# The last slice of an expert block's h is turned in the middle of the down products before it

### Which function is being tuned?

```python
def swiglu(h, w1, w3, w2):
    return (jax.nn.silu(h @ w1) * (h @ w3)) @ w2

def moe_swiglu(h, router, w1, w3, w2):
    ...
    xb = h_ext[slot_tok].reshape(n_blocks, MOE_BLOCK, D)      # blocks of 128 tokens, D = 1024

    def expert_block(args):
        xblk, e = args
        return swiglu(xblk, w1[e], w3[e], w2[e])              # inner width 3584

    yb = lax.map(expert_block, (xb, block_expert)).reshape(P, D)
    ...
```

### Which lines change?

The four transposes of slice 6 move on TensorE from after the 24 down products of slice 5 to between the 12th and the 13th. On ScalarE and VectorE the two halves of the turned slice move ahead of the last weight unit of that group of four, from behind it.

```diff
                 def down(s):
                     pe.wait_ge(heT_ready, n * NS + s + 1)
                     for j in range(JC):
+                        if s == NS - 2 and j == JC // 2:
+                            turn_h(NS - 1)
                         down_part(s, j, 0)
                         down_part(s, j, 1).then_inc(unit_done if j < JC - 1 else down_done, 1)
...
                     if s > 0:
                         down(s - 1)
-                turn_h(NS - 1)
                 if type(n) is not int or n < NBLK - 1:
                     turn_x(n + 1)
                 down_last()
...
                         if kind == "w3" and u == 0 and s > 0:
                             turn(s - 1)
+                        if (kind, s) == ("w2", NS - 2) and u == 2:
+                            turn(NS - 1)
...
                     if (kind, s) == ("w2", NS - 2):
-                        turn(NS - 1)
                         high(BLOCK_UNITS - 1)
...
                         if kind == "w3" and u == 0 and s > 0:
                             turn(s - 1)
+                        if (kind, s) == ("w2", NS - 2) and u == 2:
+                            turn(NS - 1)
                         m += 1
...
                     if (kind, s) == ("w2", NS - 2):
-                        turn(NS - 1)
                         low(BLOCK_UNITS - 1)
```

### Where does the old version spend its time?

How to read it: one execution, slowest core, us unless ns; L and a number is a source line. 1 busy time by engine, 2 the same in 40 slices (tenths; PEclk the granted TensorE clock), 3 DMA queues, 4 the chain that set the end, 5 groups by cost and what they waited for, 6 DMA issues and landing times.

```text
span 1607.7 us, 24194 instructions
## 1 busy us (share of the span) xinstructions
PE 1527.4 (95%) x8463; PEld 1322.8 (82%) x8463; DVE 1252.1 (78%) x1455; ACT 1081.7 (67%) x1387; POOL 124.9 (8%) x111
## 2 busy tenths in 40 slices
PE   7999899999999888999999999999999999999993
PEld 6888789999898777887887887887887887887883
DVE  4488655554447756998998999999999999999996
ACT  4466544443447654787787787787787887887884
POOL 0005100000002512001001001001001001002001
PEclk9999999999999988999999999999999999999997
DMA  7531144454343168999999999999999999999961
GB/s 262 179 140 71 56 155 158 157 196 165 138 158 106 53 221 324 386 378 353 382 390 349 393 371 354 394 377 361 393 376 357 390 365 369 391 379 351 396 256 64
DMA packets 193212, 446.66 MB, mean 278 GB/s; under 512 B 7560, under 2 KB 9893, under 8 KB 193141
## 3 DMA queue, kind: packets, MB, share of 16 engines
q1 hardware_dynamic: 187616, 430.01, 72.8%
q0 software_dynamic: 5056, 15.31, 2.7%
q10 hardware_dynamic: 468, 0.40, 0.1%
HBM read 438.98 MB, written 8.81 MB: 279 GB/s over the span
## 4 chain that ended last, share of the span: by engine, by line
PE 88%; DVE 5%; ACT 3%; issue 2%; DMA 1%; POOL 0%; DVEq 0%; SPq 0%; POOLq 0%; ACTq 0%
PE bank L737 80%; PE bank L1062 2%; PE bank L834 1%; PE bank L711 1%; PE bank L862 1%; ACT w_hi L1407 1%; DVE w_lo L1783 1%; DVE w_lo L462 0%; PE bank L726 0%; DVE tiles L1618 0%; PE bank L1001 0%; PE bank L809 0%; ACT tiles L1253 0%; PE bank L926 0%; PE bank L1023 0%
## 5 line engine op out<-in xcount | busy, mean ns | idle before, releaser
L1783 DVE TENSOR_TENSOR w_lo<-ring,w_hi 128x1024 fp32r<-128x1024 f32 x675 | 810.5, 1223 | 85.1 <-ACT w_hi L1407 54.7
L1407 ACT CAST w_hi<-ring 128x1024 fp32r<-128x1024 f32 x675 | 708.7, 1055 | 156.3 <-PE bank L737 155.6
L737 PE MATMUL bank<-w_hi,xg_hi 128*128 128x512 f32 x896 | 355.2, 396 | 4.7 <-DVE w_lo L1783 2.6
L737 PE MATMUL bank<-w_lo,xg_hi 128*128 128x512 f32 x896 | 349.5, 390 | 0.0
L737 PE MATMUL bank<-w_hi,xg_lo 128*128 128x512 f32 x896 | 349.1, 390 | 0.0
L462 DVE TENSOR_TENSOR w_lo<-ring,w_hi 128x1024 fp32r<-128x1024 f32 x138 | 175.4, 1273 | 143.7 <-ACT w_hi L455 143.6
L737 PE MATMUL bank<-x_hi,w_hi 128*128 128x272 f32 x864 | 258.4, 299 | 11.8 <-DVE x_lo L1506 5.8
L737 PE MATMUL bank<-x_hi,w_lo 128*128 128x272 f32 x864 | 253.3, 293 | 0.0
L737 PE MATMUL bank<-x_lo,w_hi 128*128 128x272 f32 x864 | 252.2, 292 | 0.0
L737 PEld LDWEIGHTS bank<-w_hi,xg_hi 128*128 128x128 f32 x896 | 168.2, 188 | 44.0 <-DVE w_lo L1783 9.1
L737 PEld LDWEIGHTS bank<-w_lo,xg_hi 128*128 128x128 f32 x896 | 168.1, 188 | 35.9
(11 more groups left out here) (267 smaller groups left out, 1366.4 us busy)
## 6 DMA issues: line engine op xcount, KB each, us to landing
ring<-in_moe_w_dram SPq DMA_DIRECT2D x338, 1024.0 KB, 7.4
ring<-in_w_in_dram SPq DMA_DIRECT2D x14, 2048.0 KB, 8.0
ring<-in_dense_w_dram SPq DMA_DIRECT2D x14, 2048.0 KB, 7.8
ring<-in_w_out_dram SPq DMA_DIRECT2D x4, 2048.0 KB, 9.1
y_rows<-expert_y POOLq DMA_DIRECT2D x16, 256.0 KB, 2.9
ring<-in_dense_w_dram SPq DMA_DIRECT2D x2, 1536.0 KB, 7.0
ring<-in_dense_w_dram SPq DMA_DIRECT2D x2, 1024.0 KB, 5.2
y_rows<-tiles POOLq DMA_DIRECT2D x3, 512.0 KB, 9.5
```

The lines of the kernel that those rows point to most:

```text
L737: i = pe.matmul(out, *((w, x) if w_first else (x, w)), start=start and k == 0 and p == 0, stop=stop and k == len(pairs) - 1 and p == 2)
L1407: act.copy(WH[:, (len(UNITS) + m) % NW, :], src).then_inc(hi_ready, 1)
L1783: dve.tensor_tensor(WL[:, i, :], src, WH[:, i, :].bitcast(F32), ALU.subtract).then_inc(lo_ready, 1)
```

### What were the times without the change?

| what | value |
|---|---|
| time, median of 3 runs | 1610.27 us (1609.17 to 1610.63) |
| the profiled execution's own time | 1609.56 us |
| its span | 1607.7 us |
| TensorE matmul busy | 1527.4 us, 95% |
| VectorE busy | 1252.1 us, 78% |
| ScalarE busy | 1081.7 us, 67% |
| granted TensorE clock, mean | 0.98 |
| turned slices (matmul groups of 4 transposes) | 56, 8 blocks of 7 |
| matmul w_hi x expert_hT_hi, mean of one | 391 ns |
| second block: start of the 13th of the 24 down products of slice 5 | 730.66 us |
| SyncE's DMA issues in the blocks: longest total wait | 450.7 us, for VectorE w_lo |

### Faster or slower?

Run time stayed within half a per cent, down by 0.4%.

| | before | after |
|---|---|---|
| time, median of 6 runs | 1610.10 us | 1604.12 us (1602.71 to 1605.87) |
| ratio after / before, 95% interval | | 0.996 (0.9948 to 0.9971) |
| span of the profiled execution (its own time) | 1607.7 us (1609.56) | 1601.0 us (1602.76) |
| TensorE matmul busy | 1527.4 us | 1524.0 us |
| VectorE, ScalarE busy | 1252.1, 1081.7 us | 1251.4, 1081.9 us |

What follows compares the result with a forecast made beforehand. The prediction took TensorE to bound the kernel where the change acts. Closing the hole less the split's price, 8 x (0.72 - 0.10) = 5.0 us or 0.3%, gave 1605.3 us, between 1603.6 and 1607.4.

Steps and rivals of the forecast that it cites:

- TensorE bounds the blocks: In the eight blocks TensorE was said to stand still for little else than the wait at the block's end.
- its wait for the slice's low half: At each block's end TensorE waits for the last turned slice's low half: 8 times, 4.9 us total, expected to close.
- VectorE's four weight subtractions hold up the low half: At the block's end VectorE, free only after four weight subtractions, makes the low half from 734.64 for 0.69 us.
- The size of the hole: TensorE's idle gap before slice 6's down products: 0.61 us by the waits table, 0.77 by starts, 0.72 in the sum.
- The price of the split: One more change from transposes to products: its first matmul takes 0.49 instead of 0.39 us, 0.1 us back per block.
- the slipped weight subtraction: VectorE's fourth subtraction slips 0.68 us to about 735.2; its weights are due near 736.1, so no new wait.
- The strongest rival: Slipped subtraction delays the last slice 0.68 us in most blocks; each pays 0.78, saves 0.61: about 1611.7 us; no separate chance.
- The wait for weights at the next block's start: Waits for weights at the next block's start hang on TensorE's own progress and shift with it; no size given.
- slice 6 of h is ready by the 13th product: The slice of h is finished at 729.69, before the moved transposes start at 730.66, so they don't wait.

### Why was the prediction right, and which of its terms were off?

Main cause of the measured outcome: at each of the eight block ends TensorE no longer waits for the low half of the last turned slice of h. Of the 2.09 us that passed before from the first transpose of h (733.38) to the first product of slice 6 (735.47), its own work needs 1.23 us, so 0.86 us of each block were a wait. The kernel before, with that wait taken away, the last of the 128x1024 weight units of slice 6 made ahead of the slice's halves and no transpose moved, took 1604.23 us and 119.56 us a block (its output is not the reference's); the change takes 1604.12 us and 119.59 us a block, against 1610.10 us and 120.40 us before.

Point by point:

- **That TensorE bounds the blocks and its wait for the slice's low half can go: right.** The wait, 4.9 us in 8 times, is gone from the table. TensorE's transposes done early alone made the kernel slower (1612.23 against 1609.92 us), and so did the other two engines' new order alone (1614.78 us). Both are needed: the low half needs the transposes early and a place in VectorE's order ahead of the fourth weight subtraction.
- **That VectorE's four weight subtractions hold up the low half in the kernel before: half right.** They ended at 729.61 + 4.92 = 734.53, but ScalarE had the slice rounded only at 734.02 + 0.59 = 734.61, and the low half started at 734.64. So the chain from the late transposes through ScalarE's rounding came last, by 0.08 us, and it is so in all eight blocks. The two conditions are nearly tied, and taking away one leaves the other: with the transposes alone moved early the low half waited for the fourth subtraction, which itself came later, and with the other two engines' order alone changed it waited for the transposes. In the changed kernel VectorE's order does set the time: ScalarE has rounded the slice at 731.53, and VectorE begins at 732.23, when the third weight subtraction is over. The Trainium skill, "TensorE: Matmul & The Clock Gate", section "Architectural detail: the array is 16× 32×32, not 1× 128×128", says of ScalarE's and VectorE's queues that they are strictly first in, first out. This agrees with the run in which only those two engines' order was changed: VectorE stood idle for 1.47 us ahead of the slice's subtraction, with the weight subtractions queued behind it.
- **The size of the hole was too small; this is the term that missed most.** The prediction put it at 0.72 us, between the 0.61 us of the table of waits and 0.77 us worked out with 0.11 us for each of the twelve transposes. It was 0.86 us. The table counts idle time from the modelled end of the last transpose (733.82 + 1.04 = 734.86), but a product starts before that end when nothing holds it: without the wait, 0.80 us after the start of the eight transposes (732.67 to 733.47), and 0.79 us in the changed kernel (733.02 to 733.81). The prediction counted a whole 0.11 us behind the last transpose as well. Without the wait the last of the eight starts at 732.67 + 1.04 - 0.27 = 733.44, its own length being 0.27 us, and the product starts 0.03 us behind that. The Trainium skill, in the same page's "Part 4: PE-mode transpose", has about 275 ns for a 128x128 transpose inside a kernel, measured on bf16; the float32 ones here show 272 ns. That is the length of one; from one start to the next a group of transposes takes 0.11 us.
- **The price of the split: 0.10 us forecast, about 0.03 us measured.** The prediction took the first product's longer record, 0.49 instead of 0.39 us, for the price. The first product behind the moved transposes does take 0.48 us, and the twelve products behind them take 2.86 us (730.16 to 733.02) instead of 2.72 (732.12 to 734.84, in the kernel with the wait taken away, the last weight unit first and no split), 0.14 us more. But the four transposes take 0.36 us to the next start (729.80 to 730.16) against 0.43 there (734.84 to 735.27), where the eight of x follow, and from the transposes of x to the next block 6.86 us pass (733.02 to 739.88) against 6.90 (735.27 to 742.17), so most of it comes back. The stretch from the 13th down product of slice 5 to the next block's first product (in the changed kernel, from the transposes ahead of that product) shows the sum: 741.56 - 730.66 = 10.90 us before, 739.88 - 729.80 = 10.08 us after, and 742.17 - 732.12 = 10.05 us without the wait and the split.
- **That the slipped weight subtraction costs nothing: right.** The fourth subtraction ends at 734.14, and the third weight unit of slice 6, which it makes, is used by the product at 735.27, 1.1 us later. The strongest rival, a stall there of 0.68 us in most blocks (by its own terms 1611.6 us, not 1611.7), did not show: TensorE's waits for weights stay at 2.6 us, and the blocks are alike, with 2.07 to 2.09 us before from the first transpose of h to the first product of slice 6 in each of the eight. The wait for weights at the next block's start moved with TensorE, as forecast: 0.36 us idle there before and after.
- **What was not foreseen: the change also keeps the last weight unit off the path.** With only TensorE's wait taken away from the kernel before, 0.2 us of the 0.86 us in each block came back as a wait for the last weight unit, since ScalarE and VectorE made it behind the slice's halves and it was ready at 735.67, where TensorE's load for the first product with it was due at 735.40 and the product itself at 735.62; the product started at 735.72, and that kernel took 1605.86 us. With the two put in the other order the 0.2 us went (739.77 - 732.24 = 7.53 us from the first transpose to the next block, then 7.33 us). The changed kernel has the slice's half out of the way early and ends the last weight unit at 734.30 + 1.23 = 735.53, 0.20 us ahead of the load for the first product with it (735.73).
- **That slice 6 of h is ready by the 13th product: right,** with 729.80 - (728.15 + 0.68) = 0.97 us to spare. With the transposes and both halves moved 6 products earlier still, TensorE waits for it, and the kernel took 1607.36 us, 0.50 us more in each block than the change.

Sum: the mean pace is 0.81 us a block shorter, 8 x 0.81 = 6.5 us, and the medians 6.0 us, where 5.0 us were forecast. The terms of one block give 0.86 - 0.03 = 0.83 us; the 0.02 us between are within what the starts, given to 0.01 us, and the mean pace can tell. Both terms that were off made the forecast gain too small.

### What carries over to other kernels?

A short chain over three engines at the end of a loop body is hidden by starting it earlier on all of them: its place in the order of the helper engines counts as much as the early start of its first step, and here either alone cost time (2.3 and 4.9 us). The earliest useful place is given by the last input's end in the timeline (here 0.97 us of room at the 13th product, a wait of about 0.4 us at the 7th). The size of such a hole is the distance between two starts minus the same distance where nothing waits; the idle time that the waits table gives is shorter, as it counts from modelled ends.

### What did the runs show of the hardware?

- Of pipelined instructions on TensorE, a stall of 0.86 us between starts is listed as 0.61 us idle, because the last transpose's modelled end lies 0.25 us behind the point at which the next matmul can start.
- Transposes of float32, 128x128, start 0.11 us apart in a group (0.44 us for four, where eight more follow), and a product starts 0.03 us behind the start of the last one, so that four ahead of a product take 0.36 us and eight 0.79 to 0.80 us.
- The first product behind a group of transposes shows 0.48 us instead of 0.39, and the next start comes after 0.31 to 0.32 us instead of 0.23. Some of the starts behind it come after 0.24 us: the twelve products behind the moved transposes take 0.14 us more than twelve in an unbroken run (2.86 and 2.72 us).
- A product can be held up at the load of its fixed operand, ahead of the matmul. In the kernel with only the wait for the slice's halves taken away, the last weight unit was ready at 735.67, 0.05 us behind the time at which the product was due (735.62) but 0.27 us behind the time at which its load was (735.40); the load waited until 735.72, and the block ran 0.20 us longer. The table of TensorE's matmul waits doesn't list this wait; the one of its loads does (11.7 us in 22 times, where the kernel before has 9.1 us in 14).
